# A restructured mixing stage: sample units first, gate products up front, recurrent outputs behind the levels

### What is the reference?

```python
def stick_breaking_block(q, k, v, q_pos, k_pos):          # A, for the sample in this stage
    z = einsum('bqhd,bkhd->bhqk', q, k) / sqrt(D_HEAD)
    log_1m = where(k_pos < q_pos, -softplus(z), 0.0)
    later = cumsum(log_1m, axis=3, reverse=True) - log_1m
    return einsum('bhqk,bkhd->bqhd', exp(log_sigmoid(z) + later), v)
...
def chunk_band_prompt(q, k, v, table):                     # B, own chunk + previous 8 chunks
    s = einsum('bcqhd,bckhd->bchqk', qc, kb) / sqrt(D_HEAD) + rel_bias(table, dist)
    return einsum('bchqk,bckhd->bcqhd', softmax(where(valid, s, NEG_BIG)), vb)
...
def hgrn2_block(S, xs):                                    # C, gated linear recurrence
    q, k, v, log_f = xs
    G = cumsum(log_f, axis=1)
    decay = where(causal, exp(min(G[:, :, None] - G[:, None, :], 0)), 0)
    A = einsum('bihk,bjhk,bijhk->bhij', q, k, decay)
    o = einsum('bhij,bjhv->bihv', A, v) + einsum('bihk,bhkv->bihv', q * exp(G), S)
    S_new = exp(G[:, -1])[..., None] * S + einsum('bjhk,bjhv->bhkv', k * exp(G[:, -1:] - G), v)
...
    oc = rmsnorm(oc, onorm_c) * silu(gc)
```

### What was edited?

The sample units come first (SA, SB, then the eight bands). VectorE makes all eight gate products ahead of the turns. The recurrent outputs, their squares, scalings and gates move from behind the turns into turns 9 to 12, in the tile order 0, 2, 1; the turned keys and the new states stay behind the turns. The evacuation of a unit's values moves by one turn and the split of the first weights into the turns from 9 on. The keys' products stay on GpSimd. The diff, cut to its core:

```diff
@@ project, sync
-                sp.dma_start(early["rf"][:, :, :], scratch["c"][1]...).then_inc(loaded["c"], 16)
+                sp.dma_start(early["rf"][:, :, :], scratch["c"][1]...).then_inc(loaded["f"], 16)
@@ mix
-    SA, SB = NBAND, NBAND + 1
-    width = lambda j: BW if j < NBAND else SK
+    SA, SB, FIRST = 0, 1, 2
+    NUNIT = FIRST + len(bands)
+    width = lambda j: BW if j >= FIRST else SK
+    OUT = (0, 2, 1)
@@ gpsimd
-        for turn in range(TURNS):
-            if j == SA:
-                pool.wait_ge(s_scanned, 1)
-                nc.gpsimd.tensor_tensor(wb[SA % 2][:, 0:SK], cps[:, 1:SK + 1], cps[:, 0:SK], ALU.subtract)...
-            if 1 <= i < LEVELS:
...
+        pool.wait_ge(init, 5)
+        pool.wait_ge(s_scanned, 1)
+        nc.gpsimd.tensor_tensor(wb[SA][:, 0:SK], cps[:, 1:SK + 1], cps[:, 0:SK], ALU.subtract).then_inc(w_ready, 1)
+        for i in range(1, LEVELS):
+            m = 1 << (i - 1)
+            pool.wait_ge(a_ready, i + 1)
+            pool.wait_ge(tot_ready, i - 1)
+            kv, right = halves(k, i)[:, ..., 0:m], totals(i)[:, ..., 1:2]
+            nc.gpsimd.tensor_tensor(kv, kv, right.to_broadcast(list(kv.shape)), ALU.mult).then_inc(ks_ready, 1)
@@ scalar
         for turn in range(TURNS):
...
+            n = turn - LEVELS
+            if 0 <= n < 3:
+                sum_squares(n)
+            if 0 <= n - 1 < 3:
+                scale(n - 1)
         for t in range(3):
             act.wait_ge(khT_ready, t + 1)
             nc.scalar.activation(khn[0:r, t, :], turned_keys(t)[0:r, :], ACT.Copy).then_inc(khn_ready, 1)
-        for t in range(3):
-            sum_squares(t)
-            if t:
-                scale(t - 1)
-        scale(2)
@@ vector
+        dve.wait_ge(loaded["f"], 16)
+        for i in range(1, LEVELS):
+            total(i)
         for turn in range(TURNS):
+            j = turn - 3
+            if j in (SB, FIRST + H - 1, NUNIT - 1):
+                evacuate(j)
...
             if i < LEVELS:
                 if i:
                     merge(i)            # now the queries' product alone, without the next gate product
                 if i < LEVELS - 1:
                     take(i)
+            if turn == SB:
+                dve.wait_ge(e_ready, 1)
+                nc.vector.reciprocal(rden_s[:, :], den_s[:, :]).then_inc(recip, 1)
+                dve.wait_ge(recip, 1)
+                nc.vector.tensor_scalar(wb[SB][:, 0:w], wb[SB][:, 0:w], rden_s[:, :], None, ALU.mult).then_inc(e_normed, 1)
+            if 0 <= turn - LEVELS < 2 * ring.early:
+                ring.split_dve(dve, turn - LEVELS)
+            if 0 <= turn - LEVELS - 1 < 3:
+                gate(turn - LEVELS - 1)
-        for m in range(2 * ring.early):
-            ring.split_dve(dve, m)
-        gate(0)
         new_states(0)
-        gate(1)
         new_states(1)
-        gate(2)
@@ tensor
             if i < LEVELS:
...
-                if 1 <= i <= 5:
-                    pe.wait_ge(taken_s, i)
                 if i < LEVELS - 1:
-                    for t in tiles_at(i):
+                    for t in tiles_at(i)[::-1]:
+                        if t == 2 and i:
+                            pe.wait_ge(taken_s, i)
...
+            if 0 <= turn - LEVELS < 3:
+                outputs(turn - LEVELS)
             j = turn - 2
...
         for t in range(3):
             for h in range(H):
                 last = nc.tensor.transpose(turned_keys(t)[0:r, h * P:(h + 1) * P], seg(k, t)[:, h, :], ident[:, :])
             last.then_inc(khT_ready, 1)
-        for t in range(3):
-            for h in range(H):
-                nc.tensor.matmul(psA[t][0:r, h, :], At[t][0:r, h, 0:r], v[0:r, t, c], start=True, stop=False)
...
-            last.then_inc(o_done, 1)
         pe.wait_ge(khn_ready, 3)
```

More of the change, by code:

```diff
@@ L423, in _ @@
                 sp.wait_ge(unit_done, NU)
-                sp.dma_start(early["rf"][:, :, :], scratch["c"][1].rearrange("h p t -> p h t")).then_inc(loaded["c"], 16)
+                sp.dma_start(early["rf"][:, :, :], scratch["c"][1].rearrange("h p t -> p h t")).then_inc(loaded["f"], 16)
                 for t in range(2):
@@ L1093, in mix @@
     bands = [(t, h) for t in range(2) for h in range(H)]
-    NBAND = len(bands)
-    SA, SB = NBAND, NBAND + 1
-    NUNIT = NBAND + 2
-    width = lambda j: BW if j < NBAND else SK
-    b_no = {j: i for i, j in enumerate([z for z in range(NUNIT) if z != SA])}
+    SA, SB, FIRST = 0, 1, 2
+    NUNIT = FIRST + len(bands)
+    width = lambda j: BW if j >= FIRST else SK
     LEVELS = 9
     tiles_at = lambda i: (2, 0, 1) if i <= 5 else (0, 1)
+    OUT = (0, 2, 1)
     r_of = lambda t: NEW if t == 2 else P
@@ L1159, in _ @@
         nc.gpsimd.memset(cps[:, SK:SK + 1], 1.0).then_inc(init, 1)
-        pool.wait_ge(loaded["c"], 48)
+        pool.wait_ge(loaded["c"], 32)
+        pool.wait_ge(loaded["f"], 16)
         nc.gpsimd.tensor_tensor(qp[:, :, :], q[:, :, :], f[:, :, :], ALU.mult).then_inc(qp_begun, 1)
-        for turn in range(TURNS):
-            j = turn
-            if j == SA:
-                pool.wait_ge(s_scanned, 1)
[L1166 to L1169, removed]
-            if 1 <= i < LEVELS:
[L1172 to L1177, removed]
-        for t in range(3):
+        pool.wait_ge(init, 5)
[7 more added lines that the diff above has]
+            nc.gpsimd.tensor_tensor(kv, kv, right.to_broadcast(list(kv.shape)), ALU.mult).then_inc(ks_ready, 1)
+        for n, t in enumerate(OUT):
             r = r_of(t)
-            pool.wait_ge(so_ready, t + 1)
+            pool.wait_ge(so_ready, n + 1)
             nc.gpsimd.tensor_scalar(rs[0:r, t, :], so[0:r, t, :], 1.0 / P, EPS, ALU.mult, ALU.add).then_inc(rsm_ready, 1)
-            pool.wait_ge(rsm_ready, t + 1)
+            pool.wait_ge(rsm_ready, n + 1)
             nc.gpsimd.tensor_tensor(rs[0:r, t, :], rs[0:r, t, :], mhalf[0:r, :], ALU.pow).then_inc(rs_ready, 1)
@@ L1186, in _, with sum_squares, scale @@
     def _(act):
+        def sum_squares(n):
+            t = OUT[n]
+            r = r_of(t)
+            act.wait_ge(o_done, n + 1)
+            for h in range(H):
+                last = nc.scalar.activation(on[t][0:r, h * P:(h + 1) * P], psA[t][0:r, h, :], ACT.Square, accum_out=so[0:r, t, h:h + 1])
+            last.then_inc(so_ready, 1)
+        def scale(n):
+            t = OUT[n]
+            r = r_of(t)
+            act.wait_ge(rs_ready, n + 1)
+            for h in range(H):
+                last = nc.scalar.activation(on[t][0:r, h * P:(h + 1) * P], psA[t][0:r, h, :], ACT.Copy,
+                                            scale=rs[0:r, t, h:h + 1])
+            last.then_inc(osc_ready, 1)
         for turn in range(TURNS):
@@ L1190, in _ @@
                 act.wait_ge(z_ready, j + 1)
-                act.wait_ge(e_ready, SA - 1)
                 nc.scalar.activation(ub[j % 2][:, 0:SK], psZ[:, 0:SK], ACT.Sigmoid, scale=-float(DH) ** -0.5
@@ L1194, in _ @@
             elif j < NUNIT:
-                act.wait_ge(nmax_ready, b_no[j] + 1)
+                act.wait_ge(nmax_ready, j)
                 if j >= 2:
                     act.wait_ge(wT_ready, j - 1)
-                d = den[:, bands[j][0], bands[j][1]:bands[j][1] + 1] if j < NBAND else den_s[:, :]
+                t, h = bands[j - FIRST] if j >= FIRST else (0, 0)
+                d = den[:, t, h:h + 1] if j >= FIRST else den_s[:, :]
                 w = width(j)
@@ L1207, in _ @@
                 last = nc.scalar.activation(wT[j % 2][:, 0:4, :], psW[:, 0:4, :], ACT.Copy)
-                r = P if j < NBAND else NEW
+                r = P if j >= FIRST else NEW
                 nc.scalar.activation(wT[j % 2][0:r, 4, :], psW[0:r, 4, :], ACT.Copy).then_inc(wT_out, 1)
@@ L1219, in _ @@
             nc.scalar.activation(khn[0:r, t, :], turned_keys(t)[0:r, :], ACT.Copy).then_inc(khn_ready, 1)
-        def sum_squares(t):
-            r = r_of(t)
-            act.wait_ge(o_done, t + 1)
-            for h in range(H):
[L1225 to L1234, removed]
-        for t in range(3):
-            sum_squares(t)
-            if t:
-                scale(t - 1)
-        scale(2)
     @block.vector
     def _(dve):
-        dve.wait_ge(loaded["bias0"], 16)
         dve.wait_ge(loaded["k"], 48)
@@ L1251, in merge @@
             if i == 1:
+                dve.wait_ge(tot_ready, 8)
                 dve.wait_ge(qp_begun, 1)
             else:
-                dve.wait_ge(tot_ready, i - 1)
                 dve.wait_ge(qp_ready, i - 1)
@@ L1257, in merge, with total @@
             nc.vector.tensor_tensor(qv, qv, z[:, ..., 0:1].to_broadcast(list(qv.shape)), ALU.mult).then_inc(qp_ready, 1)
+        def total(i):
+            z = totals(i)
+            if i >= 2:
+                dve.wait_ge(tot_ready, i - 1)
             if i <= 5:
@@ L1283, in take, with evacuate, gate @@
             last.then_inc(taken, 1)
+        def evacuate(j):
+            dve.wait_ge(av_done, j + 1)
+            if j >= FIRST:
+                t = bands[j - FIRST][0]
```

(100 more changed lines are left out.)

### What does the profiler show before the change?

One profiled execution on the slowest core, in us unless ns is written; L12 is line 12 of the kernel. 1 busy time (PEld: TensorE's weight loads), 2 busy tenths in 40 slices (PEclk: granted clock), 3 DMA queues, 4 the chain that ended last, 5 costly groups with the idle time before them and its releaser, 6 DMA issues. The chain is left out here.

```text
span 798.5 us, 13364 instructions; the slowest of 8 cores (782.8 to 798.5 us)
## 1 busy us (share of the span) xinstructions
PE 768.0 (96%) x5164; PEld 691.7 (87%) x5164; DVE 422.9 (53%) x861; ACT 340.9 (43%) x694; POOL 132.1 (17%) x205
## 2 busy tenths in 40 slices
PE   5989899998999999999999998898899999999998
PEld 3876568888898988989898997896799999999998
DVE  4556364456356473727465573563446766663441
ACT  4544533434334343534343345244445655553330
POOL 0001022333222232222222223232100000000000
PEclk8989999999999999999999998688889999999999
DMA  8683931405120203030200358100064545455660
GB/s 248 185 229 110 297 121 53 159 14 146 37 70 30 77 1 106 2 98 10 80 2 1 112 169 269 72 1 2 18 222 161 201 165 202 168 197 180 200 203 15
DMA packets 34815, 92.46 MB, mean 116 GB/s; under 512 B 3296, under 2 KB 19552, under 8 KB 29760
## 3 DMA queue, kind: packets, MB, share of 16 engines
q1 hardware_dynamic: 34752, 91.61, 35.8%
HBM read 83.59 MB, written 8.01 MB: 115 GB/s over the span
## 5 line engine op out<-in xcount | busy, mean ns | idle before, releaser
L1036 PE MATMUL p_psP<-p_whi,p_xhi 128*128 128x512 f32 (+1 forms) x352 | 143.4, 407 | 2.9 <-ACT p_ob L563 2.8
L1036 PE MATMUL p_psP<-p_whi,p_xlo 128*128 128x512 f32 (+1 forms) x352 | 140.2, 398 | 0.0
L1036 PE MATMUL p_psP<-p_wlo,p_xhi 128*128 128x512 f32 (+1 forms) x352 | 139.7, 397 | 0.0
L92 ACT ACTIVATE r_whi<-r_wst 128x1024 fp32r<-128x1024 f32 x72 | 73.8, 1048 | 45.9 <-DMA r_wst<-in_w_ff 45.9
L1033 PE MATMUL p_psP<-p_xhi,p_whi 128*128 128x256 f32 (+1 forms) x288 | 85.5, 297 | 3.0 <-DVE p_ob L731 3.0
L99 DVE TENSOR_TENSOR r_wlo<-r_wst,r_whi 128x1024 fp32r<-128x1024 f32 x72 | 85.7, 1218 | 0.0
L1033 PE MATMUL p_psP<-p_xhi,p_wlo 128*128 128x256 f32 (+1 forms) x288 | 83.3, 289 | 0.0
L1033 PE MATMUL p_psP<-p_xlo,p_whi 128*128 128x256 f32 (+1 forms) x288 | 82.9, 288 | 0.0
L1036 PEld LDWEIGHTS p_psP<-p_whi,p_xhi 128*128 128x128 f32 (+1 forms) x352 | 64.5, 183 | 19.5 <-ACT p_ob L563 3.2
L1036 PEld LDWEIGHTS p_psP<-p_whi,p_xlo 128*128 128x128 f32 (+1 forms) x352 | 64.3, 183 | 18.3
L1036 PEld LDWEIGHTS p_psP<-p_wlo,p_xhi 128*128 128x128 f32 (+1 forms) x352 | 64.6, 184 | 16.2
(11 more groups left out here) (256 smaller groups left out, 1624.6 us busy)
## 6 DMA issues: line engine op xcount, KB each, us to landing
r_wst<-in_w_ff SPq DMA_DIRECT2D x36, 1024.0 KB, 5.0
p_wst<-in_w_in SPq DMA_DIRECT2D x32, 512.0 KB, 9.9
p_nat<-in_np SPq DMA_DIRECT2D x14, 512.0 KB, 3.5
p_xst<-in_xp SPq DMA_DIRECT2D x14, 512.0 KB, 6.4
e_bias<-in_bias SPq DMA_DIRECT2D x2, 1280.0 KB, 9.0
scratch_b<-p_ob SPq DMA_DIRECT2D x6, 256.0 KB, 2.1
e_kvB<-scratch_b SPq DMA_DIRECT2D x1, 1536.0 KB, 7.3
p_xst<-in_x SPq DMA_DIRECT2D x4, 288.0 KB, 9.1
```

What stands on the lines that cost most here:

```text
L92: self.nc.scalar.activation(self.whi[z][:, e, :, :], self.wst[z][:, e, :, :], ACT.Copy).then_inc(self.whi_ready, 1)
L1036: last = nc.tensor.matmul(ps[0:r, :], xa[b % 2][:, kk, t * P:t * P + r], wa[z][:, kk, :], **args)
```

### How long did it take before?

| what | value |
| --- | --- |
| time before, median of 2 runs | 800.18 us (798.54 to 801.81) |
| the profiled execution: its time | 800.53 us |
| its span on the slowest core (core 2) | 798.5 us |
| spans of the eight cores | 782.8 to 798.5 us |
| mean granted TensorE clock of the cores | 0.959 (core 2) to 0.980 (core 5) |

### What did the forecast say?

TensorE was taken to bound the mixing stage; gains of 4.2 + 1 + 2.5 + 1.5 us, less up to 2, gave some 7 to 10 us, taken as 10: predicted 790 us, range 780 to 800.

### Faster or slower?

Change in run time: +0.57%.

The changed kernel takes 805.56 us (median, 796.97 to 867.9), beside 799.16 us for the kernel before, measured again on the same chip. The ratio is 1.0057, 95% interval 1.0037 to 1.0076: within 2%, and slower by a little, where a gain of 10 us was forecast. The profiled execution took 801.34 us, its slowest core spans 799.2 us.

What follows compares the result with a forecast made beforehand.

Steps and rivals of the forecast that it cites:

- TensorE bounds the stage: Mixing stage, about 495 to 578 us: TensorE is the limit, without idle time in its middle; no matmul is removed.
- the gate products would leave the path: Mixing stage: gate products no longer sit between a level and its extraction, where the extraction held TensorE 2.1 us.
- the sample units' wait for an evacuation: Sample units, formerly alone behind the levels: TensorE's 2.1 us wait for an evacuation was to go.
- the forecast took off 5: TensorE's waits in the mixing stage: 4.2 us removed, and about 1 us of smaller waits beside it.
- the later half-clock stretch: Mixing stage, mean clock 0.69 over 18 us: some 5 us lost to the clock, half counted as gain, 2.5 us.
- the sample chain would make a new one: Start of the mixing stage: the sample units' long chain could bring new waits that lower the clock; only 2.5 us counted.
- The new wait for ScalarE's copies of the turned keys: Before the state matmuls: ScalarE squares and scales the last output tile first; estimated 4 us, half hidden, up to 2 taken.
- the recurrent outputs beside the last bands: End of the mixing stage: last scalings and last gate no longer follow the state matmuls, freeing 1 to 2 us.
- The sum: Whole kernel: 4.2 + 1 + 2.5 + 1.5 us given, up to 2 taken, some 7 to 10; 10 taken.
- The way to the other side: Sample chain and wait before the states: some 20 us more at half clock, giving 802 us; slower: 0.04.

### Why was the prediction wrong?

The main cause of the outcome: the restructuring does not take TensorE's idle time out of the mixing stage, it moves it. In front of level 1 of the recurrence, near the start of the stage, TensorE now waits 3.5 us (1.9 on two of the eight cores), behind which it falls to half clock, for 3 us on one core and 30 on two others. In front of the new states it waits 3.3 us more. The stage came down from 79.9 to only 77.4 us on the mean core and hardly on the slowest (76.5 to 83.8 us over the cores before, 71.3 to 83.4 after). The feed stage behind it took 1.4 us more, and the time is that of the slowest core: 805.56 us, by the ratio 0.57% slower than before. Filling the first wait with matmuls whose result nobody uses, and nothing else, made the stage 70.7 to 73.6 us on all cores and the kernel 0.97% faster than the one before on the same chip (799.92 against 808.84 us).

On the mean core TensorE's idle time in the stage went from 8.8 to 9.6 us, and the time at half clock from 28.2 to 21.6 us, which is worth half of the difference, 3.3 us. The two make up the 2.5 us by which the stage shortened. So within the stage the clock gave a little more than was forecast for it (2.5 us), and the waits, from which most of the gain was to come, gave nothing.

- That TensorE bounds the stage and that no matmul goes away was right: it has 5164 matmuls in both kernels. Outside its waits it runs without idle time at either clock, so its pace there is the clock's.
- That the gate products would leave the path, and with them a wait of 2.1 us for the extraction of a level, was the step that failed. It looked at where they had stood, not at what they would now stand in front of. Ahead of the turns, the eight products (5.1 us) delay the sample's mask and scan and the extraction of level 0 in VectorE's queue, and the wait in front of level 1 became 3.5 us. The products are only a part of it: with them moved behind that extraction the wait was still 2.4 us on most cores. There the sample's mask, held beside a product on GpSimd, and the scan stood ahead of the extraction. So the sample units at the start, too, delay what the levels need; this is read from the timeline and was not tried apart.
- That the sample units' wait for an evacuation (2.1 us) would go was right. But the sum of TensorE's main waits in the stage went from 5.0 us (2.1, 2.1 and 0.8) to 7.9 (3.5, 3.3 and 1.1) on the slowest cores, where the forecast took off 5.
- That the later half-clock stretch would go was right, and so was the doubt that the sample chain would make a new one. It was sized at half of the old one's 5 us. On the two slowest cores the half-clock time of the stage is still 33 to 34 us (34 and 37 before).
- The new wait for ScalarE's copies of the turned keys was foreseen at up to 2 us. It took 3.3 us and ran the state matmuls at half clock (3.60 against 2.05 us). With the copies moved in front of the last scalings as well as the wait filled, the stage fell further, from 71.5 to 67.7 us. The start of the feed stage, which lost 1.4 us in the changed kernel, stayed at a low clock even so (0.63 in its first 14 us on the core shown), so that this loss comes from the wait for the keys is not shown.
- That the recurrent outputs beside the last bands would free 1 to 2 us at the end was too much. From the start of the state matmuls to the feed stage it took 5.8 us before, and 5.2 us with the keys copied early, when these matmuls run at full clock: 0.6 us. In the changed kernel itself it took 6.7 us.
- The sum did not give the figure that was taken. Its gains are 9.2 us, or 7.2 with the full 2 us taken off; 10 was counted.
- The way to the other side, a low clock held by the sample chain and by the wait in front of the states, named the right places and came to 802 us, outside the stated range. That its number is near the time is partly luck: it wanted some 20 us more at half clock, and the stage on the mean core has 6.6 us less than before. The spread over the cores was not thought of. On four undisturbed cores of another chip the mean hardly moves (793.9 to 793.2 us) while the slowest of the four goes from 796.8 to 799.0.
- The keys' products, which stay on GpSimd, end no wait of TensorE in the profile after.

On such waits the Trainium skill, "TensorE: Matmul & The Clock Gate", section "HAM oscillation — how this bites in real kernels", says that an idle gap lets the gate throttle TensorE again, so that what follows starts at half rate; the trace agrees, with 0.50 behind a 3.5 us wait, and 1.00 where the wait was filled. The same page, section "What's actually happening", says that the gate's windows run freely and do not start with the kernel. That may bear on the spread: cores with the same 3.5 us wait had 3 to 30 us at half clock. No run shows the windows themselves.

What stays open is what lets one core return to full clock after 3 us and another only after 30, with the same instructions. Open too is why a shorter wait does not always spare the clock: with the products and the keys both moved, two cores whose waits were 0.8 and 0.7 us ran 20 us at half clock behind them. It was not tried whether the same filling helps the kernel before.

### What carries over to other kernels?

When work is moved ahead of a stage, list what now queues behind it on the same engine, and what runs beside it on another that can hold it; a wait at the start of a TensorE-bound stage costs its own length and, through the clock, a share of what follows. Test the clock apart from the wait by filling the wait with matmuls whose result nobody uses: it takes three lines and tells which of the two is being paid. On several cores look at the spread of the stage, not at one trace: a change that leaves the mean and widens the spread is a slower kernel.

### What did the runs show of the hardware that was not expected?

TensorE stayed at a granted clock of 0.50 for 30.6 us in which it was busy 30.60 us: being busy in the profile does not by itself bring the clock back.

VectorE's mask of 128x32 elements took 0.18 us while GpSimd was idle. Started 0.5 to 1.2 us into a GpSimd product of 2.6 us it took 1.4 to 2.2 us, and on all sixteen cores of the two kernels with the gate products moved behind the extraction of level 0 it ended less than 0.1 us after that product. The eight gate products took 5.1 us beside that GpSimd product and 2.7 us with GpSimd idle.

On one chip the feed stage ran at a granted clock of 1.00 on all cores from 595 to 770 us, in the kernel before and in the changed kernel alike. On the two others it ran in part at a third level. On the last one, windows of the kernel with filled wait and early keys, core 0 and then core 4:

```profile
600.00:700.00 100.00, 100.00 (x752) 99.88 (x751) 60.99 (x94) 54.11 (x96) 0.00 (x0) 0.82 0.49 167
```

```profile
600.00:700.00 100.00, 100.00 (x839) 100.00 (x839) 66.20 (x102) 59.52 (x102) 0.00 (x0) 1.00 0.53 184
```

Cores 0 to 3 took 232.8 to 235.2 us for the feed stage, cores 4 to 7 220.2 to 221.8. The Trainium skill, "TensorE: Matmul & The Clock Gate", section "Seeing it yourself", tells of a current limit that takes a whole die to 13/16 of the clock once three of its cores run dense matmuls; the trace agrees on one die, with 0.82. It differs in two points, and there the measurement decides: the other die stayed at 1.00 under the same matmuls, and on another chip, in the kernel with the gate products and the turned keys both moved, cores 0 and 1 had 0.89 over the same 100 us and cores 2 and 3 of their die 1.00.
